# Both score blocks of a head at once, and modulation products spread out, in the first group of a conditioned encoder layer

## The diff under test

- In the first group (`two`, S = 256) the scores of both query blocks of a head are computed at once, into four banks (3, 4, 6, 7) instead of two; the maxima and exponentials of both blocks follow each other. The transposes of v move from bank 7 to bank 5, and the order on TensorE and ScalarE is changed to suit.
- VectorE does the two rotary products of an iteration ahead of the row sums that stood between them and the softmax.
- Ahead of the first norm only the first group's row sums are computed (units 0 to 3); the second group's silu follows the first norm.
- Each head handles half a unit (4 row sums) instead of a whole one (8), so that units 4 to 7 are done in the heads. Units 8 to 11, and the second group's sums of units 0 to 3 (loaded once more), are done in the gate stage: 6 row sums and 2 MB of transfers for each of its 8 channels.

```diff
         ada_dump = pdif[:, :, SEQS[0]:SEQS[0] + 2 * P]
+        flat3 = arena[:, 3 * KC * SMAX:]
+        shift_home = [flat3[:, o:o + 2 * TILE].rearrange("p (k n) -> p k n", k=KC) for o in (0, place_qk - 3 * KC * SMAX)]
         sigm = expd.rearrange("p x m (a n) -> p (x m a) n", n=2 * P)
...
-                load(0, ada_done, 1 + ADA_RING * g)
-                load(1, ada_done, 2 + ADA_RING * g)
+                load(0, ada_done, 1)
+                load(1, ada_done, 2)
                 load(2, p_done, 4 * g + 4)
...
                     q0 = qbase[g] + (h - 1) * B
+                    two = int(B == 2)
+
+                    def score_bank(j, m):
+                        return ps[:, 3 + m + 3 * two * j, 0:S]
...
                                 after(pe, roped[x], hg)
-                        after(pe, expd_ready, q0 + j)
+                        after(pe, expd_ready, q0 + j - two)
+                        if two and j and (not isinstance(h, int) or h >= 3):
+                            pe.wait_ge(o_var, hg - 2)
                         o = 1 - par_
...
                         pe.wait_ge(vt_copied, hg)
-                        after(pe, copied["v"], hg - 1)
+                        if two:
+                            after(pe, turned_copied, q0)
+                        else:
+                            after(pe, copied["v"], hg - 1)
                         for t in range(B):
-                            last = nc.tensor.transpose(ps[:, 7, t * P:(t + 1) * P], vh[:, 0, t * P:(t + 1) * P], ident)
+                            last = nc.tensor.transpose(ps[:, 7 - 2 * two, t * P:(t + 1) * P], vh[:, 0, t * P:(t + 1) * P], ident)
                         last.then_inc(v_turned, 1)
...
                         scores(0)
+                        if two:
+                            scores(1)
                     if do_proj:
-                        project("q", 0, 0, vt_copied, hg, part=(0, 0.75))
+                        project("q", 0, 0, vt_copied, hg, part=(0, 1 - 0.25 * (1 - two)))
                         if do_att:
...
                         pe.wait_ge(copied["v"], 8 * g + HEADS)
+                        if two:
+                            pe.wait_ge(expd_ready, q0 + 2)
                         mix_groups(0)
...
                     if do_att:
+                        if not two:
+                            if not isinstance(h, int) or h >= 2:
+                                sum_head(hg - 2)
+                            scores(1)
+                            turn(0)
+                    if do_proj:
+                        if not two:
+                            project("q", 0, 0, part=(0.75, 1))
+                        project("k", 1, 1, o_copied, hg - 1, part=(0, 0.5))
+                    if do_att and two:
+                        pe.wait_ge(expd_ready, q0 + 2)
                         if not isinstance(h, int) or h >= 2:
                             sum_head(hg - 2)
-                        scores(1)
-                        turn(0)
                     if do_proj:
-                        project("q", 0, 0, part=(0.75, 1))
-                        project("k", 1, 1, o_copied, hg - 1, part=(0, 0.5))
+                        pass
                     else:
...
                         project("k", 1, 1, part=(0.5, 1))
+                    if do_att and two:
+                        turn(1)
+                    if do_proj:
                         project("v", 2, 0, copied["q"], hg + 1, part=(0, 1 / B))
...
             act.wait_ge(c_in, 16)
-            A(sigm, c_row, ACT.Sigmoid).then_inc(c_sigmoid, 1)
+            for x in range(2):
+                A(sigm[:, 4 * x:4 * x + 4], c_row[:, 4 * x:4 * x + 4], ACT.Sigmoid).then_inc(c_sigmoid, 1)
             act.wait_ge(lam_dot, 1)
...
+                def load_ada(u, half, home, x):
+
+                    src = weights[bass.ds(u, 1), :, half * UNIT // 2:(half + 1) * UNIT // 2]
+                    act.dma_start(home, src.rearrange("a p (k n) -> (a p) k n", k=KC)).then_inc(ada_in[x], 16)
+
+                def load_later(c):
+
+                    act.wait_ge(ada_done, 11 + c if c < 2 else 2 * c + 10)
+                    load_ada(ADA_FIRST + 4 + c // 2, c % 2, spare[c % 2], c % 2)
+                    load_ada(c // 2, c % 2, shift_home[c % 2], 2 + c % 2)
+
                 def head(h, par_, do_proj, do_att):
...
-                    def load_ada(h, x):
-
-                        act.wait_ge(ada_done, 2 * h + (3 + x))
-                        src = weights[bass.ds(ADA_FIRST + h, 1), :, x * UNIT // 2:(x + 1) * UNIT // 2]
-                        act.dma_start(spare[x], src.rearrange("a p (k n) -> (a p) k n", k=KC)).then_inc(ada_in[x], 16)
-
                     if do_proj and g == 0:
-                        load_ada(h, 0)
+                        act.wait_ge(ada_done, h + 3)
+                        load_ada(ADA_FIRST + (h - par_) // 2, par_, spare[par_], par_)
                     if not do_proj:
...
                         expo(0)
+                        if two:
+                            expo(1)
+                            if do_proj:
+                                raw_out("q", 0, 0)
                         act.wait_ge(v_turned, hg)
                         after(act, pv_done, hg - 1)
-                        nc.scalar.copy(vh[:, 1, 0:S], ps[:, 7, 0:S]).then_inc(copied["v"], 1)
+                        nc.scalar.copy(vh[:, 1, 0:S], ps[:, 7 - 2 * two, 0:S]).then_inc(copied["v"], 1)
                         if not do_proj:
...
                             mix_out(1)
-                        turned_out(0)
-                        expo(1)
+                        if not two:
+                            turned_out(0)
+                            expo(1)
                     if do_proj:
-                        raw_out("q", 0, 0)
+                        if not (two and do_att):
+                            raw_out("q", 0, 0)
                         split_next(h + 1, 1 - par_, 0)
+                        if two and do_att:
+                            turned_out(0)
                     else:
...
                         mix_out(3)
-                    if do_att:
+                        if two:
+                            turned_out(0)
+                    if do_att and not two:
                         turned_out(1)
-                        if B > 2:
-                            expo(2)
+                        expo(2)
                     if do_proj:
...
                         split_next(h + 1, 1 - par_, 1)
-                        if g == 0:
-                            load_ada(h, 1)
-                    else:
+                    if do_att and two:
+                        turned_out(1)
+                    if not do_proj:
                         act.wait_ge(gate_done, 2 * KC * g + 2)
...
                 gate_weights(2)
+                if g == 0:
+                    for c in range(2):
+                        load_later(c)
...
                         gate_weights(c + 2)
+                    if g == 0 and 1 <= c < KC - 1:
+                        load_later(c + 1)
                 act.wait_ge(x1_ready, 8 * g + 8)
...
-            def first_units(u, home, groups):
+            def first_units(u, home):
                 for i in range(4):
-                    for g in groups:
-                        row_sum(mod[:, 4 * u + i, g:g + 1], home(i), g, home(i) if g else dumps[i])
-                dve.drain()
+                    row_sum(mod[:, 4 * u + i, 0:1], home(i), 0, home(i))
...
-            def later_unit(h, x, i):
+            def both_groups(c, x, home, landed, i):
+                dve.drain()
                 if i == 0:
-                    dve.wait_ge(ada_in[x], 16 * h + 32)
+                    dve.wait_ge(ada_in[x], landed)
                 for g in range(2):
-                    tile = spare[x][:, 4 * i:4 * i + 4, :]
+                    tile = home[:, 4 * i:4 * i + 4, :]
                     row_sum(modsum[:, i, g:g + 1], tile, g, tile if g else ada_dump)
                 if i == 1:
-                    c = 4 * h + (4 * ADA_FIRST + 2 * x)
                     dve.drain()
...
+            def second_group(c, x, landed):
+
+                dve.wait_ge(ada_in[x], landed)
+                for i in range(2):
+                    tile = shift_home[x - 2][:, 4 * i:4 * i + 4, :]
+                    row_sum(modsum[:, i, 1:2], tile, 1, tile)
+                dve.drain()
+                tt(mod[:, bass.ds(c, 2), 1:2], modsum[:, :, 1:2], par[:, bass.ds(V_BADA + c, 2)].unsqueeze(2),
+                   ALU.add).then_inc(ada_done, 1)
+
             def ring_tile(u):
...
-            dve.wait_ge(c_sigmoid, 1)
-            tt(c_row, c_row, sigm, ALU.mult)
-            dve.drain()
+            def silu(g):
+                dve.wait_ge(c_sigmoid, g + 1)
+                c = c_row[:, 4 * g:4 * g + 4]
+                tt(c, c, sigm[:, 4 * g:4 * g + 4], ALU.mult)
+                dve.drain()
+
+            silu(0)
             for u in range(ADA_RING):
```

(69 more changed lines are left out.)

## The program it belongs to

```python
mod = jax.nn.silu(c) @ w_ada[l] + b_ada[l]                 # (1, 6*1024), one vector c per group
sh1, sc1, gt1, sh2, sc2, gt2 = [m[:, None, :] for m in jnp.split(mod, 6, axis=-1)]
h = _rmsnorm(x, g_norm1[l]) * (1 + sc1) + sh1
proj = h @ w_in[l]
y_pool = _multiscale_pool(proj[..., :POOL_DIM], pool_w[l], pool_scale[l]) @ w_pool_out[l]
...
y_att = _diff_attention(proj[..., POOL_DIM:], cos, sin, lam, g_sub[l], lam_init) @ w_att_out[l]
gates = jax.nn.sigmoid(h @ w_gate[l] + b_gate[l])
g_pool, g_att = jnp.split(gates, N_BRANCHES, axis=-1)
x = x + gt1 * ((g_pool * y_pool + g_att * y_att) @ w_out[l])
h2 = _rmsnorm(x, g_norm2[l]) * (1 + sc2) + sh2
x = x + gt2 * _peer(h2, w_peer_q[l], peer_keys[l], peer_u[l], peer_v[l])
return _rmsnorm(x, g_final)
```

```python
s = jnp.einsum('bqhd,bkhd->bhqk', q_blk, k).astype(jnp.float32) * scale
pr = jax.nn.softmax(s, axis=-1).reshape(B, N_ATT_HEADS, 2, Q_BLOCK, S)
a = pr[:, :, 0] - lam * pr[:, :, 1]
return jnp.einsum('bhqk,bkhe->bqhe', a.astype(v.dtype), v)
```

## The kernel as it stood

| | us |
|---|---|
| time before, median of 3 runs (3208.28 to 3208.72) | 3208.61 |
| the profiled execution's own time | 3203.83 |
| its span | 3201.9 |

### Its profile

How to read it: one execution, slowest core, us unless ns; L and a number is a source line. 1 busy time by engine, 2 the same in 40 slices (tenths; PEclk the granted TensorE clock), 3 DMA queues, 4 the chain that set the end, 5 groups by cost and what they waited for, 6 DMA issues and landing times.

```text
span 3201.9 us, 48123 instructions
## 1 busy us (share of the span) xinstructions
PE 2888.0 (90%) x15143; PEld 2429.0 (76%) x15143; DVE 2257.1 (70%) x4020; ACT 1420.8 (44%) x2745; POOL 726.1 (23%) x420
## 2 busy tenths in 40 slices
PE   3676887999899857999999999989999999999997
PEld 2555875665464446898888889879999999999996
DVE  8786113665583757889999999867676677776776
ACT  2322223443210368456666666644444444444443
POOL 2531304421120000443333333321111111111110
PEclk8878998999999989999999999999999999999999
DMA  5543443121222334865666666689877777777773
GB/s 222 171 157 127 168 171 115 53 79 54 82 104 99 137 129 159 279 217 176 230 211 202 232 226 204 213 306 339 291 276 276 273 279 278 271 281 272 273 280 120
DMA packets 226596, 643.32 MB, mean 201 GB/s; under 512 B 15200, under 2 KB 132320, under 8 KB 202336
## 3 DMA queue, kind: packets, MB, share of 16 engines
q1 hardware_dynamic: 188960, 447.47, 40.6%
q0 software_dynamic: 19200, 136.32, 11.9%
q10 hardware_dynamic: 18368, 58.72, 4.8%
HBM read 583.22 MB, written 59.24 MB: 201 GB/s over the span
## 4 chain that ended last, share of the span: by engine, by line
PE 48%; issue 24%; DVE 11%; POOL 8%; DMA 4%; DVEq 3%; ACT 2%; POOLq 0%; SPq 0%; ACTq 0%
PE ps L773 32%; POOL v_lo L1839 8%; PE ps L512 6%; PE ps L527 5%; DVE arena L1347 3%; DMA ring<-in_weights 1%; DMA gate_in<-gate_scratch 1%; PE ps L672 1%; PE ps L574 1%; DVE small L1448 1%; DVE small L1450 1%; ACT arena L930 1%; PE ps L745 1%; PE ps L505 1%; DVE arena L1462 1%
## 5 line engine op out<-in xcount | busy, mean ns | idle before, releaser
L773 PE MATMUL ps<-h_b,u_hi 128*128 128x384 f32 x2048 | 524.3, 337 | 12.1 <-DVE u_lo L1584 12.1
L773 PE MATMUL ps<-v_hi,c_hi 128*128 128x512 f32 x1280 | 501.9, 392 | 3.9 <-POOL v_lo L1839 3.8
L773 PE MATMUL ps<-v_lo,c_hi 128*128 128x512 f32 x1280 | 501.9, 392 | 0.0
L773 PE MATMUL ps<-v_hi,c_lo 128*128 128x512 f32 x1280 | 500.6, 391 | 0.0
L1839 POOL TENSOR_TENSOR v_lo<-raw_v,v_hi 128x1024 fp32r<-128x1024 f32 x128 | 319.7, 2498 | 679.7 <-ACT v_hi L1093 679.7
L773 PEld LDWEIGHTS ps<-h_b,u_hi 128*128 128x128 f32 x2048 | 374.7, 189 | 23.0 <-issue 8.9
L773 PE MATMUL ps<-h_a,u_hi 128*128 128x256 f32 x2048 | 383.2, 288 | 6.0 <-DVE u_lo L1584 6.0
L1104 ACT CAST c_hi<-coef 128x256 fp32r<-128x256 f32 (+1 forms) x256 | 117.9, 460 | 593.8 <-PE ps L773 313.1
L773 PE MATMUL ps<-h_b,u_lo 128*128 128x384 f32 x1024 | 344.8, 337 | 0.0
L1784 POOL TENSOR_TENSOR w_lo<-ring,w_hi 128x1024 fp32r<-128x1024 f32 x88 | 223.9, 2551 | 524.7 <-ACT w_hi L903 470.3
L1845 POOL DMA_INDIRECT staged<-in_rows,sel_t x128 | 129.4, 1011 | 914.2 <-DVE hot2g L1650 893.7
(11 more groups left out here) (186 smaller groups left out, 5123.0 us busy)
## 6 DMA issues: line engine op xcount, KB each, us to landing
raw_u<-in_table SPq DMA_DIRECT2D x256, 512.0 KB, 5.6
raw_v<-in_table SPq DMA_DIRECT2D x256, 512.0 KB
ring<-in_weights SPq DMA_DIRECT2D x44, 2048.0 KB, 7.8
gate_scratch<-staged ACTq DMA_DIRECT2D x8, 4096.0 KB, 13.6
gate_in<-gate_scratch SPq DMA_DIRECT2D x64, 384.0 KB, 5.7
arena<-in_weights ACTq DMA_DIRECT2D x16, 1024.0 KB, 5.6
gate_in<-gate_scratch SPq DMA_DIRECT2D x64, 256.0 KB, 4.3
gate_scratch<-staged ACTq DMA_DIRECT2D x2, 3840.0 KB, 17.0
```

Of the source, the lines that this page charges most:

```text
L773: last = mm(out, a, b_, start=start and x == 0, stop=stop and x == len(pairs) - 1, skip_group_check=True)
```

## Timing with the edit

The edit hardly moved the run time (-0.47%).

The changed kernel takes 3192.74 us (median of 6 runs, 3187.99 to 3196.1) beside 3208.45 us for the kernel before. The ratio is 0.9953, with a 95% interval of 0.994 to 0.9966: 15.7 us or 0.5% faster, where 49 us were forecast.

The account below looks back on a forecast made before the run. VectorE was taken to set the pace until about 300 us. Start -21, heads -45, last head -4, gate stage +18 and its end +3 gave -49, so 3160 us, with a range of 3134 to 3188.

Parts of the forecast that it names:

- the forecast 70: Gain ahead of the gate stage: 21 us at the start, 45 over seven head periods, about 4 in the last head.
- The heads: Seven head periods: VectorE sheds row sums and a bias addition, 26.2 us a head falls to near 19.7, gaining 45 us.
- next in line: In the heads: TensorE, at some 17 to 18 us a head, stops the shortened period near 19.7 us.
- The removed work: In each head: four of eight row sums go, at a mean of 1.51 us, with one bias addition: 6.5 us.
- Both score blocks at once: In each head: both maxima in one go and earlier rotary work hide about half a microsecond more of the exponentials' wait.
- The start: Before head 0's softmax: 11 us ahead of the first norm and 10 us after it, together 21 us gained.
- The wait for a modulation transfer: At head 0's second rotary product: this wait is shed, part of the 10 us counted after the first norm.
- The last head: Last head of the first group: free of its row sums, it gains about 4 us.
- The gate stage and the end of it: Late row sums and 16 MB of transfers cost 18 us, and the stage's end 3 us.
- The slower weight transfer: In the gate stage: with a slower GpSimd it adds 4.5 us per pair of channels, 18 us in all.
- The slower GpSimd: In the gate stage: shares with a slower weight transfer the 4.5 us added per pair of channels, 18 us in all.
- The rival: Gate channels 9 us longer each (72 us), heads save only 3 us each: 3238 us; slower kernel given 0.05.

## Looking back

### Why the prediction was wrong, step by step

**The main cause of the measured outcome.** The change gained 41.7 us until the first branch product, and its gate and output stages gave 21.9 us back. The gain comes in the main from the row sums that left the start and the heads, with the order around them, and not from the four score banks: with the score blocks one after the other again in two banks, and all else kept, the kernel took 3189.7 us, no more than the changed one. How much is the fewer row sums and how much the order was not parted. With the late row sums and transfers left out, the stretch from the first branch product to the last x1 fell from 147.2 to 127.1 us (125.2 before the change) and the kernel took 3169.7 us instead of 3192.7. The gain stayed at 41.7 us rather than the forecast 70 mainly because a wait that the change itself adds holds TensorE from the third iteration on: the second query block's scores need a bank that the head variance must first release. With that variance moved ahead of two row sums, the first branch product started another 17.3 us earlier. The start is another 11.8 us of the missing 28.

**The heads: the direction was right, the step on TensorE failed.** The prediction took VectorE from 26.2 us a head by subtracting its removed work (6.5 us) and some hidden latency (0.5 us), and let TensorE come "next in line" only at 17 to 18 us, for a period near 19.7 us and a gain of 45 us. (Its two subtractions give 19.2 us; the half microsecond to 19.7 stands for TensorE, and no row gives it.) The seven periods gained 28.1 us; from iteration 3 to 7 a head takes 23.7 to 23.9 us. The forecast treated the two engines as running side by side. But the new wait on the variance puts them in series: in one iteration TensorE waited 6.54 us before the second block's scores, and only then began the 24 products of q, on which VectorE's next rotary product depends. The diff shows that wait, and its price could have been read beforehand: behind the rotary product of k VectorE does two row sums and the variance (a reciprocal of 1.75 us) before it lets TensorE go. With the variance alone moved ahead of those row sums the head took 19.3 us on average, close to the 19.7 forecast, and the kernel 3173.3 us: 19.5 us faster than the changed one. A part of this came from row sums that then met GpSimd less often; the run doesn't part the two. The first period of the changed kernel, which has neither that wait nor a variance, took 18.6 us.

**The removed work was mis-sized too.** Eight row sums at a mean of 1.51 us became four at 2.25 us, 9.0 us instead of 12.1, so 3.1 us were saved a head where 6.0 were counted. The row sums stretched from 1.2 to 3.4 us are those that start while GpSimd works on a low part of the weights. Before, that was one a head (6 of 48 in six heads); after, with half as many row sums, it was nearly two (9 of 20 in five heads). So four undisturbed row sums went, some 4.9 us, and the meetings that were added took some 1.7 us of it back. A mean over many instructions was used as if the delayed ones would go in proportion.

**Both score blocks at once brought nothing in the periods.** The half microsecond a head expected of them and of the earlier rotary work isn't there to be seen for the blocks. With the blocks apart again, and all else kept, the kernel took 3189.7 us against 3192.7, and a head 22.4 us on average from iteration 3 to 8 against 23.4 (the seven periods 156.0 us against 157.0). There TensorE waits for the variance too, but further on, at the next sum of squares behind three quarters of q, and for 4.0 us at most.

**The start: 21 us forecast, 9.2 us measured.** Up to the norm, 9.3 us came of 11: VectorE was 11.1 us ahead at the norm's scale products, but these took 5.07 us instead of 3.26, while GpSimd's low parts ran until 44.11 us, beside the first of them. The 10 us between the norm and the first maxima did not come at all. The first rotary product started 14.6 us earlier, which is 5.2 us of the 10 (VectorE had stood idle for 14.85 us before it, waiting for ScalarE's copy), and these were lost again by the first maxima. The wait for a modulation transfer that the prediction took as shed was still there: ScalarE issued that transfer only at 62.50 us, behind its copies of the pooling inputs, it took 10.5 us to land beside a weight unit, and VectorE waited 4.12 us for it between the two rotary products. Of the four row sums ahead of the first maxima one then took 3.35 us, and the first step of the rotary product of k, beside GpSimd's weights, 2.55 us instead of 0.4. That an earlier issue would have brought the rest was not tried.

**The last head** came out at 4.5 us where 4 were forecast, but not for the reason given, that it is free of its row sums. With the same row sums and the score blocks apart it took 21.6 us, only 1.4 us less than the 22.9 before, as the second block's maxima then waited 6.75 us for TensorE. The other 3.1 us of the changed kernel's 18.4 came with both blocks at once. That is one execution of each, and with the variance moved the last head took 21.3 us with both blocks at once, so the size agrees with the forecast in part by luck.

**The gate stage and the end of it: right in size, by one right reason and one wrong.** 21 us of loss were forecast and 21.9 measured: 21.1 until the output products start, where 18 were forecast, and 0.8 behind that, where 3 were. The late transfers alone added 10.8 us and the row sums on top of them 9.3. The slower weight transfer that was forecast is there: a weight unit took 10.0 us to land instead of 7.7 when only the late transfers were added, and the three such units in the chain cost 5.1 us. Some 4.5 us more were ScalarE, which issued the first late transfers ahead of its first gate. The slower GpSimd that was forecast is small: its low parts took 30.8 us of busy time in the stretch against 28.2 before. In its place stands VectorE, whose branch sums come behind six row sums for each channel. The prediction called VectorE nearly idle there and put nothing down for it. That the terms add up to the measured loss is in part luck.

**After the first group** the forecast was no difference, and the profiled executions show 4.1 us lost. No run isolates this, and it stays open; single executions of one kernel differ by as much. Behind the last x1 of the first group the kernel before takes 2774.8 us and the one without the late work 2776.0, the other four 2778.9 to 2781.5 (one execution each). The late work may cost some 3 us there too: leaving it out made the kernel 23.0 us faster, of which 20.1 lie in the gate and output stages.

**The rival** (heads held by the chain of scores, exponentials and transposes, and 9 us more for each gate channel) came in half: the heads were held by a chain between the engines, at another place than it named, and a gate channel cost under 3 us more (21.9 us over eight channels).

### What to carry to other kernels

Before counting on an engine to be "next in line", follow its first wait of each round to what releases it: a bank or buffer borrowed for a wider step brings the release of its old use into the loop, and that release should stand as early as its data allow in the other engine's order. Work moved to a stage in which its engine is idle isn't free there when it brings its own transfers and stands ahead of something short that the next stage of the chain needs; price the transfers by the rate that the stage shows, and the issuing of them on the engine that does it. And a mean over undisturbed and delayed instructions says little about what is left when some are removed: look at what delays the longest.

### What the runs showed of the hardware

A row sum of 1.2 us on VectorE took 3.4 us when GpSimd was at work on a 128x1024 subtraction, and it ended a fixed time behind GpSimd's. From the timelines of the changed kernel, first of VectorE, then of GpSimd:

```profile
190.06 3.35 DVE L1400 CUSTOM_DVE_ANT_1 arena<-arena 128x1024 f32<-128x1024 f32 x1
...
208.09 3.40 DVE L1400 CUSTOM_DVE_ANT_1 arena<-arena 128x1024 f32<-128x1024 f32 x1
```

```profile
189.31 3.03 POOL L1864 TENSOR_TENSOR w_lo<-ring,w_hi 128x1024 fp32r<-128x1024 f32 x1 [2.78 <-ACT w_hi L933]
...
207.93 2.48 POOL L1864 TENSOR_TENSOR w_lo<-ring,w_hi 128x1024 fp32r<-128x1024 f32 x1 [1.50 <-ACT w_hi L933]
```

GpSimd ends at 192.34 and 210.41 us, the row sums at 193.41 and 211.49: 1.07 and 1.08 us later, nearly the whole 1.2 us of an undisturbed row sum. All nine long row sums from iteration 3 to 8 end 1.07 to 1.09 us behind a subtraction of GpSimd. So the row sum does not run at a lower rate beside GpSimd; it waits, and then runs. The Trainium skill (SBUF — State Buffer, section "SBUF: two separate sides") describes the port pair that the two engines share as an exclusive lock, held for the whole instruction, and names a VectorE operation with two SBUF inputs against a GpSimd one that reads SBUF as a case of it; the trace agrees, with the nine row sums above.

TensorE's granted clock was 0.64 of full speed from 189 to 197 us, in which it was busy for 1.42 of 8 us, 0.63 from 197 to 203 us, and 1.00 from 203 to 209 us; its two levels are 1.2 and 2.4 GHz. The 24 products of q behind the wait took 4.83 us, where 24 such products at a granted clock of 1.00 took 2.87 us (from 255.36 us in the chain of the same execution). So the work behind that wait was 2 us dearer than the same work at the upper level. That it is this wait alone isn't shown: with the variance moved, and the wait at 0.9 to 1.4 us, the 24 products still took 4.7 to 5.4 us in three heads, and 4.0 us in two.
